# Moving the head norm's scaling from ScalarE to VectorE in the chunk loop of a mixer layer

**Trace summary.** The page is one execution under the profiler, slowest core; times in us unless marked ns, Lnnn a source line. Parts: engine busy times, 40 slices in busy tenths (PEclk is TensorE's granted clock), DMA queues, the critical chain, the costliest instruction groups (busy, mean ns, idle before and its releaser), DMA issues.

```text
span 1252.2 us, 21337 instructions; the slowest of 8 cores (1245.7 to 1252.2 us)
## 1 busy us (share of the span) xinstructions
PE 1063.0 (85%) x6497; PEld 537.6 (43%) x6497; DVE 849.4 (68%) x1992; ACT 619.3 (49%) x1181; POOL 640.3 (51%) x598
## 2 busy tenths in 40 slices
PE   4679999999988988984338777799999999999995
PEld 0145555454543434433134544344444444444442
DVE  0046657656578778787757888387777777755757
ACT  0055756445354544444557999766666555510000
POOL 1168335052038567683643776655555555435554
PEclk9877999999999989996558998999999999999998
DMA  8969947040014162434223694254464456143232
GB/s 229 210 198 237 226 151 270 1 132 5 2 35 143 51 178 57 130 116 137 68 68 94 148 235 151 98 62 51 52 69 58 51 56 68 30 130 114 101 135 84
DMA packets 105407, 138.63 MB, mean 111 GB/s; under 512 B 50128, under 2 KB 57680, under 8 KB 105296
## 3 DMA queue, kind: packets, MB, share of 16 engines
q1 hardware_dynamic: 52832, 113.56, 29.3%
q0 software_dynamic: 50448, 23.06, 15.5%
q10 hardware_dynamic: 2016, 0.67, 0.2%
HBM read 137.24 MB, written 23.07 MB: 128 GB/s over the span
## 4 chain that ended last, share of the span: by engine, by line
PE 57%; DVE 14%; ACT 11%; issue 9%; DMA 3%; SPq 2%; POOL 2%; DVEq 0%; ACTq 0%; POOLq 0%
PE pball L864 23%; PE pball L906 11%; PE pball L676 5%; PE pball L608 4%; PE pball L617 4%; ACT s_arena L1138 3%; DMA s_arena<-ctxrT 3%; PE pball L683 2%; ACT s_arena L1120 1%; DVE s_arena L1482 1%; DVE s_arena L1480 1%; SPq L396 1%; DVE s_arena L1347 1%; DVE s_arena L1345 1%; PE pball L831 1%
## 5 line engine op out<-in xcount | busy, mean ns | idle before, releaser
L864 PE MATMUL pball<-s_arena 128*128 128x512 bf16 x1344 | 290.6, 379 | 1.8 <-ACT s_arena L1138 1.8
L864 PEld LDWEIGHTS pball<-s_arena 128*128 128x128 bf16 x1344 | 131.4, 98 | 160.1 <-issue 2.0
L1744 POOL TENSOR_SCALAR s_arena<-s_arena,s_mod 128x512 bf16<-128x512 f32 (+1 forms) x144 | 105.3, 746 | 136.4 <-PE pball L617 63.9
L906 PE MATMUL pball<-s_arena 128*128 128x512 bf16 x672 | 145.4, 379 | 0.5 <-DMA s_arena<-w_down 0.5
L676 PE MATMUL pball<-s_arena 128*128 128x512 bf16 x512 | 120.8, 389 | 4.2 <-ACT s_xt L1017 4.2
L1176 ACT ACTIVATE s_xt<-pball,s_fcb,s_fcw 128x512 f32<-128x512 f32 x112 | 87.0, 781 | 71.9 <-PE pball L864 71.5
L1854 POOL TENSOR_TENSOR s_arena<-s_xt 128x512 bf16<-128x512 f32 x56 | 71.3, 1273 | 91.4 <-ACT s_xt L1167 87.0
L1661 DVE SCALAR_TENSOR_TENSOR s_xt<-pball,s_fcw,s_xt 128x504 f32<-128x504 f32 x112 | 82.4, 738 | 50.8 <-ACT s_xt L1176 50.8
L608 PE MATMUL pball<-s_arena 128*128 128x512 bf16 (+1 forms) x448 | 109.1, 392 | 0.0
L617 PE MATMUL pball<-s_arena 128*128 128x512 bf16 x416 | 102.7, 392 | 0.0
L906 PEld LDWEIGHTS pball<-s_arena 128*128 128x128 bf16 x672 | 65.7, 98 | 79.8 <-issue 1.0
(11 more groups left out here) (250 smaller groups left out, 2111.3 us busy)
## 6 DMA issues: line engine op xcount, KB each, us to landing
s_arena<-xoT SPq DMA_DIRECT2D x12, 2048.0 KB, 10.7
s_arena<-w_ada SPq DMA_DIRECT2D x64, 256.0 KB, 4.2
s_arena<-w_up POOLq DMA_DIRECT2D x42, 256.0 KB, 5.9
s_arena<-w_ada SPq DMA_DIRECT2D x4, 2048.0 KB, 26.2
s_arena<-xT SPq DMA_DIRECT2D x4, 2048.0 KB, 9.3
s_xt<-x SPq DMA_DIRECT2D x16, 512.0 KB, 5.3
x1s<-s_arena SPq DMA_DIRECT2D x16, 512.0 KB, 3.0
s_arena<-x1s SPq DMA_DIRECT2D x16, 512.0 KB, 3.6
```

The costliest lines, as they stand in the source:

```text
L864: mm = pe.matmul(PB[2 * ((u + 3) % 4) + w], lhsT=w_up[fc % NWU][:, w, k, :], rhs=h2T[:, k, g * 512:(g + 1) * 512], start=(k == 0), stop=(k ...
L906: mm = pe.matmul(PB[b + hlf], lhsT=gT[fc][:, i * 128:(i + 1) * 128], rhs=w_dn[fc][:, hlf * 512:(hlf + 1) * 512], start=(fc == 0), stop=(fc ...
L1744: ins = pool.tensor_scalar(out=hTs[sl % 2][:, k, g * W:(g + 1) * W], in0=xin[:, k, :], scalar1=mod[:, 8 + k, vec:vec + 1], scalar2=mod[:, ...
```

**Old kernel.**

- time, median of 2 runs: 1257.86 us (1251.45 to 1264.27)
- profiled execution: 1253.96 us, span of its slowest core 1252.2 us
- spans of the 8 cores: 1245.7 to 1252.2 us
- busy share TensorE, VectorE, ScalarE, GpSimd: 85%, 68%, 49%, 51%
- chain that ended last, by engine: TensorE 57%, VectorE 14%, ScalarE 11%
- ScalarE head norm (L1120): 64 instructions, 479 to 507 ns each
- VectorE shift (L1610): 16 instructions, 153 to 1914 ns, median 611

**Computes.**

```python
NORM_HEAD, EPS, ALPHA = 128, 1e-5, 2.0 ** 0.25

def _normalize(xf):
    mu = jnp.mean(xf, -1, keepdims=True)
    var = jnp.mean(jnp.square(xf - mu), -1, keepdims=True)
    return (xf - mu) * lax.rsqrt(var + EPS)

def head_norm(y, g):
    B, L, W = y.shape
    yf = _normalize(y.astype(jnp.float32).reshape(B, L, W // NORM_HEAD, NORM_HEAD))
    return (yf.reshape(B, L, W) * g).astype(y.dtype)

# in mlstm_branch: both directions are summed
h = h[:, :MLSTM_HEADS] + jnp.flip(h[:, MLSTM_HEADS:], 2)

def mixer_out(y_a, h_b, o_pre, norm_g, w_out):
    y = head_norm(jnp.concatenate([y_a, h_b], -1), norm_g)
    y = jnp.concatenate([y[..., :GMLP_W], y[..., GMLP_W:] * jax.nn.sigmoid(o_pre)], -1)
    return jnp.einsum('blw,wd->bld', y, w_out)

# in reference:
x = layer_norm(ALPHA * x + g1 * mixer_out(ya, hb, o_pre, mix_norm_g[l], w_out[l]), ln1_g[l], ln1_b[l])
f_x = conv_ffn(x * (1 + sc2) + sh2, w_up[l], ffn_conv_w[l], ffn_conv_b[l], w_down[l], rows)
```

**Patch.** The four per-head operations that normalise a chunk leave ScalarE's program. VectorE takes them, where it computed the shift, each as one `tensor_scalar` that subtracts the mean and multiplies by the reciprocal deviation. The shift, its tile and its semaphore are dropped. ScalarE's `h_rstd` takes over the wait that keeps the tile of reciprocal deviations from being overwritten.

```diff
         def h_rstd(c):
             act.wait_ge(s_hmv, c + 1)
+            if c >= 2:
+                act.wait_ge(s_hn, c - 1)
             r = rstd[:, 4 * (c % 2):4 * (c % 2) + 4]
...
-        def h_norm(c):
-            act.wait_ge(s_hsh, c + 1)
-            for h in range(4):
-                n, t = 4 * (c % 2) + h, Hq[c % 2][:, h * 128:(h + 1) * 128]
-                ins = act.activation(out=t, in_=t, func=AF.Identity, bias=nmh[:, n:n + 1], scale=rstd[:, n:n + 1])
-            ins.then_inc(s_hn, 1)
...
         for p in range(NT + 4):
-            if 0 <= p - 1 < NT:
-                h_norm(p - 1)
             if 0 <= p - 2 < NT:
                 yT_ev(p - 2)
...
-        def h_shift(c):
+        def h_norm(c):
             dve.wait_ge(s_hrs, c + 1)
-            if c >= 2:
-                dve.wait_ge(s_hn, c - 1)
-            n = 4 * (c % 2)
-            dve.scalar_tensor_tensor(out=nmh[:, n:n + 4], in0=mv[:, n:n + 4, 0], scalar=-1.0, in1=rstd[:, n:n + 4], op0=ALU.mult, op1=ALU.mult).then_inc(s_hsh, 1)
+            for h in range(4):
+                n, t = 4 * (c % 2) + h, Hq[c % 2][:, h * 128:(h + 1) * 128]
+                ins = dve.tensor_scalar(out=t, in0=t, scalar1=mv[:, n, 0:1], scalar2=rstd[:, n:n + 1], op0=ALU.subtract, op1=ALU.mult)
+            ins.then_inc(s_hn, 1)
...
             if p < NT:
-                h_shift(p)
+                h_norm(p)
```

**After the run.** Run time went up by 1.9%.

The changed kernel takes 1279.52 us (median of 11 runs), the kernel before 1254.33 us (median of 10) beside it, so the medians differ by 25 us. The estimate of the ratio over the runs of both is 1.0189 with a 95% interval of 1.0153 to 1.0225: slower, by about 24 us, and the interval contains 1.02. The profiled execution of the changed kernel has spans of 1270.3 to 1274.9 us, against 1245.7 to 1252.2 us before.

What follows compares the result with a forecast made beforehand. ScalarE was taken to set the chunk loop's pace, VectorE close behind; after the change, VectorE's wait for GpSimd would add 12 x 2.1 = 25 us, less some 3 us, to the profiled 1254 us: 1275 us, predicted as 1274, range 1250 to 1287.

Steps and rivals of the forecast that it cites:

- ScalarE set the pace: Chunk loop: ScalarE busy 18.98 of 20 us, chunk 8.8 us; without waits 8.1 us, some 8 us less over the loop.
- Four scalings cost VectorE about 0.65 us: VectorE, in place of the tiny shift: four 128x128 operations at about 0.16 us each, 0.65 us per chunk.
- The first scaling waits for the rest of the multiplication: At the shift's place: first slips in after GpSimd's multiply, others stand behind its addition; residual sum about 2.4 + 0.4 us later.
- The period grows from 8.8 to 10.9 us: Chunk loop: 8.1 + 2.8 = 10.9 us per chunk, 2.1 us more, in 12 chunks with GpSimd's affine pair: 25 us.
- two late shifts: Chunk loop of the kernel before: two shifts already waited, so some 3 us come off the 25 us.
- The other way out: In the 0.14 us gap between GpSimd's operations: VectorE keeps its four together, GpSimd waits; 0.6 us per chunk saved, about 1246 us.

**Why the prediction was right, and which term was mis-sized.**

The prediction gave 1274 us with a range of 1250 to 1287 us, and the kernel took 1279.52 us. The main cause of the slowdown is a wait. In each of the 12 chunks in which GpSimd runs its affine step, VectorE's four scalings take 3.25 to 3.79 us (slowest core) in place of 1.11 us, because one of them stands behind GpSimd's addition of 128x1024 float32, which takes 2.4 us. With that addition left out, the stretch from the first head-norm instruction to the first up-projection matmul took 141.5 us in place of 168.0 us, and the kernel fell from 1.9% above the kernel before to 0.4% below it (1244.0 against 1249.1 us, median spans of cores 4 to 7, as for all times of kernels with something left out or replaced). The kernel before didn't react to the same removal (1250.5 us).

The prediction added 12 times 2.1 us, 25 us, to a profiled 1254 us and took 3 us off. That makes 1276 us; it wrote 1275 and forecast 1274. The profiled execution of the changed kernel took 1276.46 us.

Point by point:

- *ScalarE set the pace, and VectorE was close behind; with no wait the period would fall from 8.8 to 8.1 us and some 8 us would be saved.* Right in kind, and somewhat too good. The trace of the kernel before has 8.75 to 8.80 us between the shifts of most chunks, though the busy times that the prediction names for it don't show a period. With five moment reads (1.06 us of VectorE's work, next to the 1.11 us of the scalings) at the scaling's place, which meet no wait, VectorE set the pace, the period was 8.29 us in most chunks and the kernel took 1243.6 us, 5.5 us below the kernel before. With only the old shift left there, the period was 8.09 us in most chunks and the kernel took 1238.8 us, 10 us below, but then the chain ran over several engines and a store.
- *Four scalings cost VectorE about 0.65 us.* This step missed, twice over. The price came from eight operations of the same shape ahead of the scan that took 2.44 us, by taking off the whole 1.15 us of the GpSimd operation among them. But VectorE went on during part of it: where none of the eight waits, the trace has one every 0.20 us, and four would be 3 x 0.20 + 0.27 = 0.87 us. And those operations have one per-partition operand (273 to 284 ns each), while the scaling has two, the mean and the reciprocal deviation; one lasts 332 to 346 ns without a wait, and four took 1.11 us. It hardly moved the sum: the forecast had the four end 0.65 + 2.8 = 3.45 us after their start, and they took 3.40 us. That is luck: the 0.46 us of work that the forecast lacked is offset by the rest of the multiplication, beside which part of it goes on, and by the one scaling more that gets through ahead of the addition.
- *The first scaling waits for the rest of the multiplication, and the others fall behind the addition.* Right in kind. In 10 of the 12 chunks (slowest core) two got through between the multiplication and the addition, not one, and the third took 2.38 us; in the other two chunks only one got through, and the second took 2.49 and 2.50 us. The four took 3.57 and 3.25 us there, much like the 3.4 us of the others, since either way one of them waits out the addition and the residual sum comes behind all four.
- *The period grows from 8.8 to 10.9 us, 2.1 us more in 12 chunks.* The measured mean is 10.78 us against 8.91 us on the slowest cores, and 10.75 against 8.77 us on core 4. The loop, up to the first up-projection matmul, is 22.3 us longer, against 25 less 3 = 22 us forecast. That they meet is in part luck. On core 4 the difference is made of 11 periods, each 2.0 us longer, 1.0 us less in the first four chunks and 1.0 us more behind the last; the 3 us taken off for two late shifts (1.91 and 1.58 us) stand for something that only the slowest core had twice.
- *Nothing changes behind the loop* (a term that the prediction didn't have). The other 2 us lie in the up projection, from the start of its first to that of its last matmul 298.7 to 300.3 us on the eight cores, against 297.4 us on seven cores before and 299.9 us on one. They go with the granted clock of its first 20 us, counted from its first matmul: in both kernels it takes 297.4 us on cores where that is 1.00, 298.7 us where it is 0.92, and 299.9 to 300.3 us where it is 0.83 to 0.84, so partly at 1.2 in place of 2.4 GHz. The scalings' wait isn't needed for it: with the shift in place of the scalings, the shortest loop of all, it took 298.7 to 299.9 us on cores 4 to 7. What sets when the clock falls stays open.
- *The other way out: VectorE keeps its four operations together and GpSimd waits.* It didn't happen in any of the 12 chunks. The addition started 0.14 us after the multiplication's end as before, and lasted 2.36 to 2.42 us where it had lasted 2.35 to 2.37 us.

Two other accounts were ruled out. If the scalings had been too much work, or had waited for ScalarE's reciprocal deviations, leaving out an instruction of GpSimd would have changed nothing; it brought them from 3.4 us down to between 1.1 and 1.6 us. And five moment reads of the same tile, put at the same place with the same wait ahead and about the same work, took 1.06 us beside both of GpSimd's operations, with a kernel time of 1243.6 us. That also rules out that GpSimd's own work had become the limit, as it is all there in that kernel.

The Trainium skill's page "SBUF — State Buffer", section "Who interferes with whom", gives a mechanism: VectorE and GpSimd share a pair of SBUF ports under an exclusive lock, which whoever issues first holds for the whole instruction when VectorE streams one tensor through both its ports; an instruction of VectorE with two inputs in SBUF contends with a GpSimd instruction that reads SBUF; and one with at most one SBUF input outside the two-port modes isn't touched. By that rule, the trace agrees in all three kinds: the scaling stood behind GpSimd's addition and took 2.38 us, the 128x4 shift with two SBUF inputs took 0.61 us beside GpSimd and 0.15 us alone, and the moment reads took 1.05 to 1.07 us in every chunk. The Trainium skill's page "VectorE: DVE Perf Modes", section "Mode 2×_2P — use both read ports for one tensor", says that a float32 tensor_scalar from SBUF to SBUF handles two elements in a cycle that way. By that rule, the trace agrees: in the last layer norm of the kernel before 1024 elements took 812 ns and 512 took 541 ns, scaling in the same way, 271 ns for 512 more, or 0.53 ns each, where moment reads need 676 - 277 = 399 ns for 384 more, 1.04 ns each. That it is this mode, and not another trait of the instruction, which makes the scaling stand behind GpSimd is the Trainium skill's account; no run here took the mode away and kept the instruction.

**What to carry to other kernels.**

Before work moves to VectorE, look at what GpSimd does at that moment, not only at VectorE's idle time. A tiny instruction that ends exactly when a GpSimd operation ends is the sign: here a shift of 4 columns took 0.61 us, and what replaced it inherited that wait and added the next one. A series of short VectorE instructions that need what GpSimd also needs can be split by one long GpSimd operation, and then costs about that operation's whole length per round (2.3 us of waiting on 1.1 us of work here). And take the gain as the distance to the next limit, not as the work taken away: ScalarE lost 1.65 us per chunk, some 26 us in 16 chunks, and the kernel gained 5.5 us with 1.06 us of VectorE work that met no wait in that place, and 10 us with only the shift there.

**What the runs showed of the hardware that was not expected.**

- In 10 of 12 chunks two scalings got through between two dependent GpSimd operations whose recorded gap is 0.14 us: in one of them the second started at 711.73, the addition at 711.86, and the third, started at 711.98, stood. The addition took 0.05 us longer there. In the other two chunks the second scaling stood though its recorded start is 0.04 to 0.05 us ahead of the addition's, and the addition was no longer than before.
- The scaling, with a second per-partition operand and a second operation, costs more than a multiplication by one such operand: 332 to 346 ns against 273 to 284 ns for 128x128 float32, and one every 0.26 us (1.11 us for four) against one every 0.20 us. Which of the two differences costs was not separated.
- Leaving GpSimd's addition out made the changed kernel faster than the kernel before (0.996): with 1244.0 us against 1249.1 us, or against 1250.5 us for the kernel before without the same addition, the move itself looks like a small gain as long as the scalings meet no second GpSimd operation. The ranges of the three overlap.
- The up projection's length could be read off the granted clock of its first 20 us: 297.4 us at 1.00, 298.7 us at 0.92, 299.9 to 300.3 us at 0.83 to 0.84, on 16 cores of two kernels.
